# Output projection weights in the query and gate sections, 22 projection units in the first pass, and the V rows of three heads added by VectorE

## The chip, the cores and the metric

The kernel runs on one core of a Trainium2 chip. The metric is device time in microseconds (us) of one execution; less is better. The time before is the median of three runs. One further execution was taken with the hardware profiler, and every row below is from that one.

## The reference, cut to what matters

One layer over 9 tiles of 128 tokens (tile 0 holds 112 zero rows and 16 learned ones, tiles 1 to 8 the sequence), model width 1024, everything in float32:

```python
n = rmsnorm(h, norm_mix_g)
u, vm, o_pre, i_pre, f_pre, qs, ks_, vs = split(n @ w_in)
ym = mlstm_mixer(u, vm, o_pre, i_pre, f_pre, ...)      # chunked recurrence, 4 heads
ys = stick_breaking_mixer(qs, ks_, vs, ...)            # causal over blocks of 128, 8 heads
h = h + concatenate([ym, ys]) @ w_out
n = rmsnorm(h, norm_ffn_g)
# peer_ffn, for each token and each of 8 heads:
q = n @ w_query; s = q . sub_keys                      # two halves, 128 keys each
eidx = the 16 best of the pair sums; g = softmax of them
act = gelu(n . expert_u[eidx])                         # 16 rows of 1024 gathered per head
out = sum over k of (g * act) * expert_v[eidx]         # 16 more rows gathered
h = h + out; out = rmsnorm(h[128:], norm_final_g)
```

## The kernel before, in words

**The two halves of the work.** The mixers need the projections `n @ w_in` of every tile; the feed-forward part needs, for six of the tiles (`PASSES`, tiles 1, 2, 3, 5, 7, 8), 128 gathers of U rows and 128 of V rows each, 0.5 MB a gather. Tiles 4 and 6 (`DENSE`) are done densely at the end, with all expert rows streamed through once.

**The front.** `ITEMS` (lines 133 to 181) is an order written out by hand: pairs of a position and an item, sorted, and walked by every engine in its own program. A *unit* is one tile's projection with one 512-column section of `w_in`; the front does 34 units, each as two halves at positions 2i and 2i+1. In between stand the gate steps of every tile (`raw`, `forget`, `sums`, `rows`, `back`), the mixing of tile 1 (`mix` items, steps 0 to 97), and then the folds, which multiply `w_query` into the sub-keys, the scores of heads 0 to 2 and the choice of experts for head 0.

**The slots.** After the front every engine walks the same numbered slots: slot n holds the n-th dot product of the gathered U rows on VectorE (line 1990), 128 a pass, six passes, from slot 0. `UNIT_SLOTS` (line 185) puts the other 18 units, in four parts, into slots 4 to 84; `FOLD_SLOTS` (line 186) the last 20 of 32 folds. Mixing of tile 2 starts at slot 14: its three key blocks lie in slots 35 to 59, its tail, with `w_out`, from slot 85. Head h of the first pass has slots 16h to 16h+15; its scores are at `SCORES_AT` (slots 20, 36, 52, 68, 84 for heads 3 to 7).

**The gathers.** GpSimd issues them in one order: U row n+16, V row n, U row n+17 and so on (`gather_u`, `gather_v`, lines 1212 to 1243). U rows of the first pass lie in 4 ring slots, later 5 and 6; a gather waits until the dot product of the row that was there is done. V rows lie in 6 ring slots up to element 54, then 7, from 63 on 8, from 92 on 9. They are summed in sets of four by TensorE (`sum_set`, 16 matmuls with the spread weights `lw` into `acc`), set v at slot 4v+20, and a V gather waits for the set that used its ring slot. Heads named in `BY_TOKEN` (line 59; 35 to 46 of 48 before) do it otherwise: `add_row` on VectorE multiplies row e with its weight and adds it to the tile's sum, at slot e+18, and the V gather waits for that addition; the first of each four waits for all four rows.

**Where the weights lie.** `weights` in SBUF has six 2 MB sections (u, ks, qs, v, so, vs, line 119) and the gates. When a section's last unit is done, it is used again. Before: `w_out` (4 MB) goes over u and ks after the unit (8, ks), for tile 1's mixing; when that is done (`mixed`), two quarters of `w_query` go there (`load_w_q(0)`, `(1)`, item `mix 84`); a third goes over qs after (8, qs), a fourth over v after (8, v); `w_out` is loaded a second time over so and vs (`load_w_out(i, 1)`) for the mixing of tile 2 and later. All these are issued by SyncE (SP) in its own order (lines 865 to 880 and 1052 to 1096). A unit's result is taken by ScalarE (`take_unit`, line 1299) into a staging buffer and stored to DRAM by SP (`store_unit`, line 831).

**Names of the prediction's steps.** `store_unit` L831, `load_w_out` L865, `load_w_q` L874, `load_mix` L882, `slot_free` L1190, `gather_u` L1212, `gather_v` L1225, `take_unit` L1299, `make_sp` L1812, `dot` L1976, `add_row` L2003, `project` L2233, `fold` L2251, `sum_set` L2511. L2177 is the helper of all matmuls, L1260 ScalarE's copy, L1643 and L1635 VectorE's two-input operations.

Of the kernel before, what the change touches and what calls it, by code (L numbers as in the profile page):

```python
# [26 lines left out]
D = 1024  # L27
# [31 lines left out]
BY_TOKEN = tuple(range(35, 47))  # L59
# [49 lines left out]
for _R in range(PH, LAST * PH):  # L109
# [4 lines left out]
    while not 3 <= _at % TOPK <= 13:  # L114
# [14 lines left out]
Q_SECTIONS = ("u", "ks", "qs", "v")  # L129
ACC_FOLDS = 24  # L130
# [21 lines left out]
for _T in range(TILES):  # L152
    _at, _by = {0: (0.6, 3), 1: (3.6, 3)}.get(_T, (12.6 + 6 * (_T - 2), 3))
# [19 lines left out]
put(61.5, ("fold", (4, 8)))
put(62.5, ("soft", 0))
put(63.5, ("scores", 1))
put(65.4, ("picks", 0))
put(65.5, ("fold", (8, 12)))
put(66.5, ("scores", 2))
put(68, ("soft", 1))
put(2 * len(UNITS_A) + 5.5, ("load", 2))  # L180
# [12 lines left out]
STAGED = [u for u in UNITS_A + UNITS_B if u[1] in ("v", "so", "vs")]  # L193
# [227 lines left out]
def program(nc, xT, xn_in, w_in, w_gates, w_out, w_queryT, sub_t, mlstm_w, gain_cols,  # L421
            gate_bias, expert_u, expert_v, u_blocks, out):
    with ExitStack() as ctx:
# [23 lines left out]
        w_out_at = [weights[:, i * KC * MIX:i * KC * MIX + KC * D].rearrange("p (k n) -> p k n", k=KC) for i in (0, 4)]  # L447
# [360 lines left out]
        def _(sp):  # L808
# [22 lines left out]
            def store_unit(u):  # L831
# [219 lines left out]
            for kind, what in ITEMS:  # L1051
# [6 lines left out]
                if kind == "unit":  # L1058
# [4 lines left out]
                    if what == (LAST, "qs"):  # L1063
                        load_w_q(2)
# [1601 lines left out]
```

## Time and profile before

| | us |
|---|---|
| median of 3 runs | 3277.95 (3265.51 to 3281.3) |
| the profiled execution's own time | 3280.88 |
| its span, first to last instruction | 3279.1 |
| TensorE busy in the span | 2649.7 (81%) |
| VectorE busy | 2133.0 (65%) |
| GpSimd busy (issuing gathers) | 1624.3 (50%) |
| ScalarE busy | 796.2 (24%) |
| mean granted TensorE clock | 0.882 of full speed |

The profiled execution is 2.9 us above the median, and 1.8 us lie outside its span. An engine's busy share is a mean over stages: the page cuts the span into 40 slices of 82 us, and the windows below into shorter ones. The slot at which the program stands at a time is read from VectorE's dot products: the n-th of them, counted from the first, is slot n.

### The profile page before, as it was taken

Reading aid. Unit: us, or ns where it says so; the run is one execution under the profiler, and the core shown is the slowest. Engines: PE = TensorE matmul, PEld = TensorE weight load, DVE = VectorE, ACT = ScalarE, POOL = GpSimd, SP = SyncE. Lnnn points to the kernel's source line nnn. Section 1 sums busy time; section 2 is a strip of 40 time slices with the busy share of each in tenths; the row PEclk is TensorE's granted clock in tenths of the full one; section 3 lists DMA queues with packets and bytes.
Section 4 is the critical chain, followed back from the end, with each engine's and each line's share of the span. In section 5 each row is a group of like instructions: output and inputs, shape, how many; then the busy total and the mean of one; then the engine's idle time right before and its main releaser. Section 6 shows DMA issues by size and latency. Waiting matters only on the chain.

```text
span 3279.1 us, 36246 instructions
## 1 busy us (share of the span) xinstructions
PE 2649.7 (81%) x12372; PEld 1685.6 (51%) x12372; DVE 2133.0 (65%) x5237; ACT 796.2 (24%) x1766; POOL 1624.3 (50%) x1567
## 2 busy tenths in 40 slices
PE   8999988556667757777767778667799999899998
PEld 6898644224334334444434444344466666566665
DVE  4441565448868668787687787677387765566556
ACT  2232222112213223223133133388011101000001
POOL 0000465565545555554555555776354564455543
PEclk9999999777787778787788878777899999999999
DMA  6103899898979898998898988999999999999997
GB/s 249 45 28 141 268 344 344 337 363 315 357 298 347 314 339 329 356 350 302 313 331 321 365 320 323 365 393 386 359 382 378 375 401 402 377 403 401 401 401 302
DMA packets 339759, 1075.93 MB, mean 328 GB/s; under 512 B 33972, under 2 KB 74104, under 8 KB 338552
## 3 DMA queue, kind: packets, MB, share of 16 engines
q0 software_dynamic: 221184, 805.40, 64.9%
q1 hardware_dynamic: 118392, 268.21, 22.0%
q8 instruction: 100, 1.64, 0.2%
q14 instruction: 83, 0.68, 0.1%
HBM read 1031.13 MB, written 42.35 MB: 327 GB/s over the span
## 4 chain that ended last, share of the span: by engine, by line
PE 60%; issue 12%; DVE 8%; DMA 7%; ACT 5%; another core or an unknown queue 4%; POOL 3%; SPq 0%; DVEq 0%; ACTq 0%; POOLq 0%
PE bank L2177 22%; PE xs_ahead L2177 17%; PE xs L2177 15%; PE acc L2177 6%; DVE work L1990 2%; DMA weights<-u_blocks 2%; DVE work L1635 1%; POOL work L1240 1%; ACT work L1260 1%; DMA work<-expert_u,chosen 1%; POOL work L1220 1%; DMA work<-expert_v,idx_v 1%; DMA out<-y 1%; DVE work L1643 1%
## 5 line engine op out<-in xcount | busy, mean ns | idle before, releaser
L1220 POOL DMA_INDIRECT work<-expert_u,chosen x716 | 770.3, 1076 | 832.5 <-DVE dots L1990 333.0
L1240 POOL DMA_INDIRECT work<-expert_v,idx_v x516 | 522.1, 1012 | 576.8 <-PE acc L2177 382.4
L1990 DVE CUSTOM_DVE_ANT_0 work<-work,xs 128x1024 f32<-128x1024 f32 x420 | 507.4, 1217 | 46.9 <-PE xs_ahead L2177 12.0
L2177 PE MATMUL xs_ahead<-work 64*128 64x128 f32 (+3 forms) x1746 | 427.1, 402 | 100.5 <-ACT weights L1260 44.3
L2177 PE MATMUL bank<-weights 128*128 128x256 f32 x2048 | 472.7, 385 | 40.8 <-DMA weights<-u_blocks 40.2
L2177 PEld LDWEIGHTS bank<-weights 128*128 128x128 f32 x2048 | 394.5, 193 | 149.7 <-issue 77.3
L1990 DVE CUSTOM_DVE_ANT_0 work<-work 128x1024 f32<-128x1024 f32 x296 | 361.5, 1223 | 159.9 <-DMA work<-expert_u,chosen 146.9
L2177 PEld LDWEIGHTS xs_ahead<-work 128*128 128x128 f32 (+1 forms) x1746 | 262.5, 214 | 254.4 <-issue 209.0
L2177 PE MATMUL acc<-work,lw 128*32 128x512 f32 x2064 | 328.2, 691 | 59.4 <-DMA work<-expert_v,idx_v 57.7
L2177 PE MATMUL bank<-weights,n2T 128*128 128x256 f32 x1024 | 278.0, 433 | 91.0 <-ACT lw L1260 50.3
L2177 PEld LDWEIGHTS bank<-weights,n2T 128*128 128x128 f32 x1024 | 222.7, 222 | 158.7 <-issue 122.7
L1635 DVE TENSOR_TENSOR work<-work,weights 128x256 f32<-128x256 f32 x128 | 54.6, 426 | 376.7 <-ACT work L1507 308.1
L1507 ACT ACTIVATE work<-bank 128x256 f32<-128x256 f32 x128 | 49.2, 384 | 863.9 <-PE bank L2177 639.5
L2177 PE MATMUL xs<-work 128*128 128x512 f32 x512 | 240.6, 592 | 0.0
L2177 PE MATMUL xs_ahead<-work,neg_tri 128*128 128x512 f32 (+1 forms) x176 | 127.9, 818 | 102.1 <-issue 54.8
L1635 DVE TENSOR_TENSOR work<-work 128x512 f32<-128x512 f32 (+3 forms) x156 | 125.5, 822 | 103.6 <-PE xs_ahead L2177 62.7
L2177 PE MATMUL xs<-work,weights 128*128 128x128 f32 x1472 | 173.5, 279 | 3.9 <-DMA weights<-w_in 3.9
L2177 PEld LDWEIGHTS acc<-work,lw 128*32 128x32 f32 x2064 | 66.7, 120 | 212.6 <-issue 146.9
L2177 PEld LDWEIGHTS xs<-work,weights 128*128 128x128 f32 x1472 | 170.2, 195 | 6.4 <-DMA weights<-w_in 4.2
L2177 PE MATMUL xs<-weights,work 128*128 128x512 f32 x368 | 169.4, 605 | 0.8 <-ACT weights L1260 0.8
L1240 POOL DMA_INDIRECT work<-expert_v,chosen x112 | 113.4, 1012 | 47.4 <-issue 33.5
L2177 PE MATMUL xs_ahead<-weights,work 128*128 128x512 f32 x256 | 122.1, 629 | 15.2 <-DMA weights<-w_out 10.7
(281 smaller groups left out, 3486.6 us busy)
## 6 DMA issues: line engine op xcount, KB each, us to landing
weights<-u_blocks SPq DMA_DIRECT2D x128, 512.0 KB
work<-expert_v SPq DMA_DIRECT2D x128, 512.0 KB
work<-kv_dram SPq DMA_DIRECT2D x72, 256.0 KB
w_dram<-weights SPq DMA_DIRECT2D x8, 2048.0 KB
weights<-w_dram SPq DMA_DIRECT2D x32, 512.0 KB
weights<-w_in SPq DMA_DIRECT2D x6, 2048.0 KB
work<-expert_u,chosen POOLq DMA_INDIRECT x716
mix_dram<-work SPq DMA_DIRECT2D x34, 256.0 KB, 2.4
```

The costliest lines, as they stand in the source:

```text
L1220: pool.indirect_dma_start(out=slot(s), out_offset=None, in_=expert_u, in_offset=bass.IndirectOffsetOnAxis(ap=chosen[:, G % PICKED_HEADS, k ...
L1240: pool.indirect_dma_start(out=slot(s), out_offset=None, in_=expert_v, in_offset=bass.IndirectOffsetOnAxis(ap=picks, axis=0)).then_inc(v_la ...
L1260: return nc.scalar.activation(out_, in_, ACT.Copy, scale=scale)
L1507: nc.scalar.activation(g_d[j % D_G], bank[6][:, 0:D_TOKENS], ACT.Gelu).then_inc(gelu_d_ready, 1)
L1635: return nc.vector.tensor_tensor(out_, a, b, op)
L1643: return nc.vector.scalar_tensor_tensor(out=out_, in0=a, scalar=s, in1=b, op0=op0, op1=op1)
L1990: nc.vector.tensor_tensor_reduce(slot(s), slot(s), rows, 1.0, 0.0, ALU.mult, ALU.add, dots[:, d:d + 1]).then_inc(dotted, 1)
L2177: return nc.tensor.matmul(out_, lhsT, rhs, start=start, stop=stop, skip_group_check=True)
```

## The change

It moves weights to other sections and units to other places, and names three more heads for `add_row`. What it computes is the same.

- `UNITS_A` loses the units (2, qs) to (8, qs); `UNITS_B` gets them, has its order changed, and `FRONT_B` is 6: the front does 30 units, of them 2v, 3v, 4v, 2qs, 2so, 2vs last, and the slots do 22 (`UNIT_SLOTS`, slots 3 to 81).
- The gate items of tiles 2 to 8 and the `mix` items of tile 1 stand closer: a step of 4.4 and 2.4 positions for 6 and 3, and the mixing in 27 positions for 35.
- The first `w_out` goes over qs and so, right after (1, so). After `mixed` 1 the sections qs and so of `w_in` are loaded again (4 MB that were not loaded before). The quarters of `w_query` go over u and ks right after (8, ks), over v after (8, v) and over qs after (8, qs).
- qs units of tiles 2 to 8 use the common staging buffers.
- Folds 12 to 15 stay where they were; the later 16 move from slots 2 to 11 and 53 to 70 to slots 31 to 44 and 59 to 82. `ACC_FOLDS` is 16.
- `BY_TOKEN` gets heads 1, 2 and 3: 48 V rows of the first pass are added by VectorE at slots 34 to 81, and the sets 4 to 15 are not summed by TensorE.

```diff
-BY_TOKEN = tuple(range(35, 47))
+BY_TOKEN = (1, 2, 3) + tuple(range(35, 47))
...
-           + [(T, n) for T in range(2, TILES) for n in ("u", "ks")] + [(T, "qs") for T in range(2, TILES)])
-UNITS_B = [(int(x[0]), x[1:]) for x in '2v 2so 2vs 3v 3so 3vs 4v 4so 4vs 5v 6v 7v 8v 5so 5vs 6so 6vs 7so 7vs 8so 8vs'.split()]
-FRONT_B = 3
+           + [(T, n) for T in range(2, TILES) for n in ("u", "ks")])
+UNITS_B = [(int(x[0]), x[1:]) for x in '2v 3v 4v 2qs 2so 2vs 3qs 3so 3vs 5v 6v 7v 8v 4qs 4so 4vs 5qs 6qs 7qs 8qs 5so 5vs 6so 6vs 7so 7vs 8so 8vs'.split()]
+FRONT_B = 6
...
-Q_SECTIONS = ("u", "ks", "qs", "v")
-ACC_FOLDS = 24
+Q_SECTIONS = ("u", "ks", "v", "qs")
+W_OUT_IN = (("qs", "so"), ("so", "vs"))
+ACC_FOLDS = 16
...
-    _at, _by = {0: (0.6, 3), 1: (3.6, 3)}.get(_T, (12.6 + 6 * (_T - 2), 3))
+    _at, _by = {0: (0.6, 3), 1: (3.6, 3)}.get(_T, (12.6 + 4.4 * (_T - 2), 2.4))
...
-put(58.3, ("fold", (0, 4)))
-put(59.5, ("scores", 0))
...
+put(50.2, ("fold", (0, 4)))
+put(51.2, ("scores", 0))
...
-UNIT_SLOTS = dict(zip((4, 9, 13, 17, 21, 25) + tuple(range(26, 86, 5)), UNITS_B[FRONT_B:]))
-FOLD_SLOTS = {at: n for n, at in enumerate([-6, -5, -4, -3, 2, 3, 4, 5, 8, 9, 10, 11]
-                                           + [53,54,58,59,64,65,69,70], 12)}
+UNIT_SLOTS = dict(zip((3, 6, 9, 12, 15, 18, 21, 23, 25, 27, 35, 37, 45, 47, 49, 51, 53, 55, 63, 68, 73, 78), UNITS_B[FRONT_B:]))
+FOLD_SLOTS = {at: n for n, at in enumerate([-6, -5, -4, -3, 31, 32, 33, 34, 41, 42, 43, 44]
+                                           + [59, 60, 61, 62, 67, 72, 77, 82], 12)}
...
             def load_w_out(i, again):
 
-                n = (("u", "ks"), ("so", "vs"))[again][i]
-                sp.wait_ge(unit_done, ORDINAL[(LAST, n)])
+                n = W_OUT_IN[again][i]
+                sp.wait_ge(unit_done, ORDINAL[(LAST if again else 1, n)])
...
             def load_w_q(i):
                 n = Q_SECTIONS[i]
                 sp.wait_ge(unit_done, ORDINAL[(LAST, n)])
-                if n in ("u", "ks"):
-                    sp.wait_ge(mixed, 1)
...
-                    if what == (LAST, "ks"):
+                    if what == (1, "so"):
                         load_w_out(0, 0)
                         load_w_out(1, 0)
-                    if what == (LAST, "qs"):
-                        load_w_q(2)
+                    if what == (LAST, "ks"):
+                        load_w_q(0)
+                        load_w_q(1)
...
                 if kind == "mix" and what == 84:
-                    load_w_q(0)
-                    load_w_q(1)
+                    sp.wait_ge(mixed, 1)
+                    for n in W_OUT_IN[0]:
+                        load_section(n)
...
-                    if u == (LAST, "v"):
-                        load_w_q(3)
+                    if u in ((LAST, "v"), (LAST, "qs")):
+                        load_w_q(Q_SECTIONS.index(u[1]))
```

## Rows read from the trace of the kernel before

**Rows 1.** The page: busy tenths in 40 slices of 82 us.

```profile
PE   8999988556667757777767778667799999899998
DVE  4441565448868668787687787677387765566556
DMA  6103899898979898998898988999999999999997
```

**Rows 2.** Windows of 50 us, all engines, with granted clock and DMA share.

```profile
core 0: us, PE busy (x) PEld busy (x) DVE busy (x) ACT busy (x) POOL busy (x), PEclk, DMA share, GB/s
150.00:200.00 50.00, 50.00 (x431) 47.77 (x430) 28.37 (x103) 17.70 (x47) 0.00 (x0) 1.00 0.06 23
...
350.00:400.00 50.00, 50.00 (x220) 31.20 (x223) 31.40 (x87) 15.87 (x31) 19.42 (x20) 1.00 0.81 272
400.00:450.00 50.00, 46.72 (x196) 22.72 (x188) 30.64 (x90) 13.27 (x36) 30.09 (x29) 1.00 0.82 299
450.00:500.00 50.00, 44.37 (x191) 21.51 (x192) 31.08 (x76) 13.87 (x24) 30.97 (x29) 0.97 0.97 369
```

**Rows 3.** VectorE in order of time: the dot products of slots 34, 56, 81 and 128.

```profile
447.87 1.23 DVE L1990 CUSTOM_DVE_ANT_0 work<-work 128x1024 f32<-128x1024 f32 x1 [0.83 <-DMA work<-expert_u,chosen]
...
519.80 1.23 DVE L1990 CUSTOM_DVE_ANT_0 work<-work 128x1024 f32<-128x1024 f32 x1 [1.29 <-DMA work<-expert_u,chosen]
...
620.51 1.23 DVE L1990 CUSTOM_DVE_ANT_0 work<-work 128x1024 f32<-128x1024 f32 x1 [13.04 <-DMA work<-expert_u,chosen]
...
781.33 1.23 DVE L1990 CUSTOM_DVE_ANT_0 work<-work 128x1024 f32<-128x1024 f32 x1 [0.25 <-issue]
```

**Rows 4.** TensorE in order of time: folds, a half, head 0's scores, a unit, a set.

```profile
305.87 3.86 PE L2177 MATMUL acc<-subT,weights 128*128 128x128 f32 x32
309.57 3.74 PE L2177 MATMUL xs<-work,weights 128*128 128x128 f32 x32
313.14 3.62 PE L2177 MATMUL bank<-weights,n2T 128*128 128x256 f32 x16
...
327.44 7.03 PE L2177 MATMUL xs<-weights,work 128*128 128x512 f32 x16
...
428.57 1.92 PE L2177 MATMUL acc<-work,lw 128*32 128x512 f32 x16
```

**Rows 5.** SP's issues in order of time: the load for tile 1's mixing.

```profile
109.42 0.32 SPq L891 DMA_DIRECT2D work<-mix_dram  x1
```

**Rows 6.** TensorE at the first matmul of tile 1's mixing; a window with w_out's load.

```profile
117.18 1.95 PE L2177 MATMUL xs_ahead<-work,w_qk 128*128 128x128 f32 x16
...
250.00:260.00 10.00, 10.00 (x91) 10.00 (x91) 2.31 (x11) 2.99 (x12) 0.00 (x0) 1.00 1.00 377
```

**Rows 7.** A key block of tile 1 in order of time: TensorE, then VectorE, then TensorE.

```profile
184.84 1.71 PE L2177 MATMUL xs_ahead<-work 64*128 64x128 f32 x16
...
190.75 1.29 DVE L1635 TENSOR_TENSOR work<-work,before 128x512 f32<-128x512 f32 x2
...
196.05 1.02 PE L2177 MATMUL xs_ahead<-work,neg_tri 128*128 128x512 f32 x2
```

**Rows 8.** Windows between slots 34, 56 and 82: busy times of all engines.

```profile
447.90:519.80 71.90, 63.38 (x284) 32.20 (x282) 43.52 (x101) 21.49 (x38) 46.39 (x45) 0.98 0.98 374
519.80:623.00 103.20, 73.95 (x299) 33.00 (x300) 48.98 (x131) 19.08 (x35) 57.24 (x58) 0.87 0.85 304
```

**Rows 9.** Groups of lines: additions by token, and the gathers of V rows.

```profile
L1643 DVE SCALAR_TENSOR_TENSOR y<-work,w,y 128x1024 f32<-128x1024 f32 x63 | 81.2, 1288 | 0.1
...
L1240 POOL DMA_INDIRECT work<-expert_v,chosen x112 | 113.4, 1012 | 47.4 <-issue 33.5 <-PE acc L2177 13.9
```

**Rows 10.** Groups of GpSimd's gathers in slots 34 to 80.

```profile
L1240 POOL DMA_INDIRECT work<-expert_v,idx_v x50 | 50.0, 999 | 55.9 <-PE acc L2177 43.8 <-issue 12.2
```

**Rows 11.** GpSimd and VectorE in order of time: U row 37, issue and dot product.

```profile
447.67 0.96 POOL L1220 DMA_INDIRECT work<-expert_u,chosen  x1 [0.30 <-issue]
...
459.18 1.23 DVE L1990 CUSTOM_DVE_ANT_0 work<-work 128x1024 f32<-128x1024 f32 x1 [4.03 <-DMA work<-expert_u,chosen]
```

**Rows 12.** SP and TensorE in order of time: the second w_out and its reader.

```profile
636.51 0.43 SPq L870 DMA_DIRECT2D weights<-w_out  x1
...
653.54 5.65 PE L2177 MATMUL xs_ahead<-weights,work 128*128 128x512 f32 x8 [10.74 <-DMA weights<-w_out]
```

**Rows 13.** A window of the dense part, at the highest rate.

```profile
2900.00:3000.00 100.00, 100.00 (x348) 65.91 (x347) 60.17 (x86) 5.97 (x17) 53.00 (x46) 1.00 1.03 402
```

More of the change, by code:

```diff
@@ L167 @@
 put(21.1, ("load", 1))
-for _m, _at in ((0, 22), (3, 22.5), (5, 23.5), (6, 24), (7, 25), (9, 27), (11, 28), (14, 30), (15, 31), (18, 32), (19, 34), (20, 35), (21, 36), (23, 36.8), (25, 38), (26, 38.5), (29, 40), (30, 40.5), (33, 42), (34, 42.5), (37, 44), (38, 44.5), (71, 46), (75, 48), (76, 49), (77, 51.5), (79, 52), (81, 52.5), (83, 53), (84, 53.5), (92, 55), (93, 56), (97, 57)):
+for _m, _at in ((0, 21.8), (3, 22.2), (5, 23.0), (6, 23.4), (7, 24.2), (9, 25.8), (11, 26.6), (14, 28.2), (15, 29.0), (18, 29.8), (19, 31.4), (20, 32.2), (21, 33.0), (23, 33.64), (25, 34.6), (26, 35.0), (29, 36.2), (30, 36.6), (33, 37.8), (34, 38.2), (37, 39.4), (38, 39.8), (71, 41), (75, 42.7), (76, 43.4), (77, 44), (79, 44.4), (81, 44.8), (83, 45.2), (84, 45.6), (92, 47), (93, 48), (97, 49)):
     put(_at + 0.3, ("mix", _m))
-put(57.8, ("rows1", 1))
-put(58.3, ("fold", (0, 4)))
-put(59.5, ("scores", 0))
[L173 to L180, printed above, removed]
+put(49.8, ("rows1", 1))
+put(50.2, ("fold", (0, 4)))
+put(51.2, ("scores", 0))
+put(53, ("fold", (4, 8)))
+put(54, ("soft", 0))
+put(55, ("scores", 1))
+put(57.2, ("picks", 0))
+put(57.3, ("fold", (8, 12)))
+put(58.3, ("scores", 2))
+put(59.6, ("soft", 1))
+put(2 * (len(UNITS_A) + FRONT_B) - 0.5, ("load", 2))
 ITEMS = [x for _, x in sorted(FRONT, key=lambda f: f[0])]
 MIX_STEPS = [x[1] for x in ITEMS if x[0] == "mix"] + [TAIL_AT + AHEAD_AT]
-UNIT_SLOTS = dict(zip((4, 9, 13, 17, 21, 25) + tuple(range(26, 86, 5)), UNITS_B[FRONT_B:]))
-FOLD_SLOTS = {at: n for n, at in enumerate([-6, -5, -4, -3, 2, 3, 4, 5, 8, 9, 10, 11]
-                                           + [53,54,58,59,64,65,69,70], 12)}
+UNIT_SLOTS = dict(zip((3, 6, 9, 12, 15, 18, 21, 23, 25, 27, 35, 37, 45, 47, 49, 51, 53, 55, 63, 68, 73, 78), UNITS_B[FRONT_B:]))
+FOLD_SLOTS = {at: n for n, at in enumerate([-6, -5, -4, -3, 31, 32, 33, 34, 41, 42, 43, 44]
+                                           + [59, 60, 61, 62, 67, 72, 77, 82], 12)}
 LATE = sorted([(at, 0, ("unit", u)) for at, u in UNIT_SLOTS.items()] + [(at, 1, ("fold", n)) for at, n in FOLD_SLOTS.items() if n >= ACC_FOLDS])
@@ L192 @@
     ORDINAL[_u] = 1 + len(ORDINAL)
-STAGED = [u for u in UNITS_A + UNITS_B if u[1] in ("v", "so", "vs")]
+STAGED = [u for u in UNITS_A + UNITS_B if u[1] in ("v", "so", "vs") or u[1] == "qs" and u[0] > 1]
 GATE_STEPS = ("raw", "sums", "rows", "back")
@@ L842, in store_unit @@
                         k_stored, 16)
-                elif n == "qs":
+                elif n == "qs" and T == 1:
                     sp.dma_start(mix_dram[T][:, 3 * MIX:4 * MIX].rearrange("p (c t) -> p c t", c=4),
@@ L857, in all_stored @@
                 wait(sp, k_stored, 16 * (T + 1))
-                wait(sp, q_stored, 16 * T)
+                wait(sp, q_stored, 16 * min(T, 1))
             def store_top(T):
@@ L1309, in take_unit @@
                     copy(k_stage[T % 2], src4).then_inc(unit_taken, 1)
-                elif n == "qs":
-                    wait(act, q_stored, 16 * (T - 1))
+                elif n == "qs" and T == 1:
                     copy(q_stage[T % 2], src4, SD ** -0.5).then_inc(unit_taken, 1)
@@ L2237, in project @@
                 if part == 0:
-                    pe.wait_ge(w_landed[n], 16)
+                    pe.wait_ge(w_landed[n], 32 if n in W_OUT_IN[0] and T > 1 else 16)
                     pe.wait_ge(n_ready, T + 1)
@@ L2400, in f @@
                     for k in range(k0, k0 + 4):
-                        last = mm(bank[4 + n][:, :], yT[:, k, :], w_out_at[min(T, 2) - 1][:, k, n * 512:(n + 1) * 512], k == 0,
+                        last = mm(bank[4 + n][:, :], yT[:, k, :], w_out_at[min(T, 2) - 1][k // 4][:, k % 4, n * 512:(n + 1) * 512], k == 0,
                                   k == KC - 1)
```

15 lines of the change are left out of this document (9 added, 6 removed).

## The prediction

> **What bounds the kernel now.** I read the page's slices first [rows 1]. TensorE is at 8 to 9 tenths in the first seven slices while the DMA engines, after the first loads, are nearly idle until the fourth; from then on the DMA engines stand at 8 to 9 tenths to the end, and VectorE at 4 to 8. So there are two stages with different limits. The 50 us windows [rows 2] make the first exact: TensorE is busy 50.00 of 50 us at 150 and at 350 us, 46.72 from 400, 44.37 from 450, with the clock at 1.00 and 0.97. The front and the slots up to some 500 us are TensorE's. Nothing removed from another engine shortens them, and TensorE work taken out of them shortens them one for one.
>
> Slots are dated by the dot products [rows 3]: slot 34 at 447.87, slot 56 at 519.80, slot 81 at 620.51, slot 128 at 781.33. From slot 56 on a slot takes 3.6 us, (781.3 - 519.8)/72. Two gathers of 0.5 MB are 1.05 MB, 2.6 us at the 402 GB/s of a window late in the run [rows 13]; the first pass is above this floor, with a DMA share of 0.85 between slots 56 and 82 [rows 8]. What holds it there is in the gathers' group [rows 10]: in slots 34 to 80 GpSimd sits 43.8 us waiting for TensorE's `acc` sets before V gathers, and the U gathers queue behind these. After the first pass the change touches nothing, and every step is tied to a slot; what is won or lost by slot 128 is still there at the end.
>
> **Part 1, the front.** Head 0's scores come after halves 0 to 59 before and 0 to 51 after: 8 halves fewer. A half is 3.65 us: the next operation starts 3.57 after it, 309.57 to 313.14, and a whole unit takes 7.3 (ks, qs, u) or 7.0 (v, so, vs) [rows 4]. 8 x 3.65 = **-29.2 us** at the scores.
>
> Two things give back. First, `w_out` (4.2 MB) is now issued just ahead of tile 1's mixing load, on the same SP queue. The load goes out at 109.4 [rows 5], and the first matmul that needs it starts at 117.2; a weight load moves 377 GB/s [rows 6], so 4.2 MB are 11.1 us from about 107.5, and the 1 MB behind them lands near 123. TensorE would wait some 5 us: **+5** (ends: 0, if the queue lets the small loads through, and +8).
>
> Second, tile 1's mixing has fewer halves between its steps. At a key block the z matmuls end at 186.5, VectorE's last operand is ready at 192.0, and TensorE uses it at 196.05 [rows 7], 4 us late for want of nothing. After, one half and one set of raw gates (5.6 us) stand in that gap instead of two halves, with a convolution ahead on VectorE, so about 1 us is left to wait. I see three such places (the first scores of the mixer, this one, the turn of the output): **+4** (ends 0 and +10). Reloading qs and so (4.2 MB) and the two quarters of `w_query` (4.2 MB) falls in a stretch where the DMA engines are idle: 8.4 MB at 377 GB/s are 22 us, and head 0's first fold comes about 20 us after the first of them is issued, needing only the first three loads (17 us). Nothing, and +3 if that cover is short. Sum at the scores: -20.
>
> **Part 2, from the scores to slot 56, TensorE's sum.** Before: 4 units in the front (28.3), 12 units in slots 4 to 54 (84.0), 22 folds at 0.96 (21.1), 9 sets at 1.9 (17.1): 150.5. After: 4 units (28.3), 6 qs units (43.8), 11 others (77.0), a part of the one in slot 55 (1.8), 20 folds (19.2), 4 sets (7.6): 177.7 [rows 4]. So **+27**: nearly all that the front gave is due again before slot 56, the densest stretch being slots 45 to 58, with six units. Against it stand TensorE's idle times: 3.3 of the 50 us from 400, 5.6 of those from 450 [rows 2], 8.5 of the 71.9 us between slots 34 and 56 [rows 8]. They are waits in the chains of tile 2's mixing and for V rows; with more units between the steps and fewer sets I take **-8** (ends 0 and -12). At slot 56: -20 + 27 - 8 = about -1.
>
> VectorE has to keep up. Between slots 34 and 56 it is busy 43.5 us [rows 8], and 22 additions at 1.29 [rows 9] make it 71.9, against about 82 us that TensorE's sum leaves: covered, but without it they would fill the stretch as long as it was.
>
> **Part 3, slots 56 to 82.** Before, 103.2 us [rows 8]. TensorE has two units and six sets less here and is not the bound (74 of 103). VectorE: 49.0 + 26 x 1.29 = 82.5. DMA: 304 GB/s for 103.2 us are 31.4 MB, 78 us at 402. V slots now come free by VectorE's own additions, so the 43.8 us of waiting [rows 10] no longer stand between a late set and the next U row; such a wait is behind the 13.0 us that slot 81 stood [rows 3]. Floors of 82.5 and 78 can't be met by engines that wait for each other; I take 90: **-13** (ends 0 and -20).
>
> **Part 4, the second w_out.** Its second half is issued at 636.5 and TensorE stands 10.7 us for it at 653.5 [rows 12]. The last units end 3 slots sooner, about 10 us: most of the wait goes. It held the sets, through them the V slots; between 0 and 10.7 I take **-5**, since the gathers were partly ahead.
>
> The removed turns and spreads of three heads are under 2 us, on engines with room. GpSimd issues as many gathers as before.
>
> **What a page says against it.** A gather by token takes GpSimd 1012 ns while VectorE does the additions, which read two SBUF operands [rows 9]; a gather for a set takes 999 [rows 10]. So an addition doesn't hold the gather's issue. The Trainium skill, SBUF — State Buffer, "SBUF: two separate sides", says that a VectorE operation with two SBUF inputs and a GpSimd operation that reads SBUF lock each other out of a shared port pair for the whole instruction. By that rule the gathers would wait for additions; the trace's durations don't show it.
>
> **Sum.** -1 - 13 - 5 = -19; the terms are good to a few us each, and I write -18. Against the profiled execution 3280.9 - 18 = 3262.9; it stands 2.9 above the median, so 3278 - 18 = **3260**.
>
> **Rivals.** (a) *The debt eats it.* TensorE's sum is paid in slots 45 to 58 and slots 56 to 82 don't run faster, since the DMA engines, at 0.98 between slots 34 and 56 [rows 8], have the stall somewhere else. For it: TensorE's own balance up to slot 56 is -2 before any stall. Against it: the 43.8 us of V waits are real and their cause goes. -1 to -4: 3275.
> (b) *V waits were the bound from slot 34 on.* Then slots 34 to 82 run at VectorE's floor of 71.9 + 82.5 and some: 160 for 175.1. At slot 34 the balance is -20 + 10.8 (three more units of 21.6 less 4 folds and part of a unit, with rows 4) = -9; with -15, -5 for w_out and 5 to 8 less idle: -36, 3242. For it: VectorE's waits for U rows shrink. Against: TensorE's sum for slots 45 to 58, some 59 us for 13 slots, stands in its way.
> (c) *Slower: VectorE waits for V rows.* Place: `add_row` at each fourth row, slots 34 to 73, while V has 6 slots. Row e+3 can be gathered only when row e-3 is added; from there to the addition of e VectorE has three dot products, two additions and 2 us of other work, 8.5 us. The gather needs 0.3 + 0.94 and its landing. U row 37 was issued by 448.6 and used at 459.2 [rows 11], 10.6 us. With that each of ten sets stalls VectorE 3.3 us, and while tile 2's mixing runs VectorE and TensorE wait for each other, so it comes on top of both: slots 34 to 56 take 82 + 18, 56 to 82 take 90 + 15, 205 for 175; with -9 at slot 34, and -4 for w_out, +17: 3295. It decides from a landing of about 9 us on; below 7.3 there is no stall. Against: 10.6 us was with the DMA engines fully loaded, and VectorE's pace unloads them.
> (d) *The page's rule holds here.* A gather waits out an addition: 2 x (1.0 + 0.3) + 2 x 1.29 = 5.2 us a slot for GpSimd, for 48 slots 249 us instead of 175: +74, less 9 at slot 34 and 5 for w_out, 3338. The 1012 ns speak against it.
>
> **How the numbers follow.** Chances: forecast 0.45, (a) 0.22, (b) 0.17, (c) 0.13, (d) 0.03. A measurement of this kernel can tell about 0.5%, 16 us, from no change. The forecast lies just beyond that; its terms (front ends, idle, part 3) spread it some 12 us either way, and I put 0.30 of its 0.45 beyond 16 us. Faster: 0.30 + 0.17 + 0.02 of (a) = 0.49. Slower: 0.12 of (c) and 0.03 of (d) = 0.15. Same: 0.36. The range leaves out the lower third of (b), the upper half of (c), and (d): 3236 to 3290. Faster and no change hold most of the chance; the forecast's own range is 3248 to 3272.
>
> **What would show it.** Head 0's scores at about 293 us instead of 313; a TensorE wait of some 5 us at the first mixing matmul, named after `m_top` or another tile of that load; TensorE at full in the windows up to slot 56, and slot 56 at 515 to 522; slots 56 to 82 in about 90 us, GpSimd's wait for `acc` sets gone from slots 34 to 80, replaced by short ones for VectorE's additions; no wait of TensorE for w_out after tile 2. It is wrong if slot 34 is not ahead of 443, if VectorE's additions show idle time before them for `expert_v` beyond 10 us in total, or if slots after 128 run at another pace than before.

## The result and the profile after

The change makes the kernel slower: 3295.76 us (median of 35 runs, 3278.58 to 3313.19) against 3276.39 us for the kernel before on the same chip, a ratio of 1.0056, 95% interval 1.0043 to 1.0070: some 18 us. One of the 35 executions of the kernel before took 6168.45 us, which the median doesn't feel. The prediction said 3260, range 3236 to 3290. The profiled execution has a span of 3291.3 us, 12.2 more than before.

The slots are dated as in [rows 3], by VectorE's dot products, here those of slots 34, 56, 57, 73, 81 and 128 of the kernel after; the columns are start, duration, engine, operation, and in brackets the idle time just before and what ended it:

```profile
448.39 1.22 DVE L1993 CUSTOM_DVE_ANT_0 work<-work 128x1024 f32<-128x1024 f32 x1 [1.24 <-DMA work<-expert_u,chosen]
...
529.67 1.27 DVE L1993 CUSTOM_DVE_ANT_0 work<-work 128x1024 f32<-128x1024 f32 x1
...
545.15 1.23 DVE L1993 CUSTOM_DVE_ANT_0 work<-work 128x1024 f32<-128x1024 f32 x1 [11.40 <-PE xs_ahead L2180]
...
605.33 1.23 DVE L1993 CUSTOM_DVE_ANT_0 work<-work 128x1024 f32<-128x1024 f32 x1 [10.22 <-DMA work<-expert_u,chosen]
...
644.72 1.23 DVE L1993 CUSTOM_DVE_ANT_0 work<-work 128x1024 f32<-128x1024 f32 x1 [11.60 <-DMA work<-expert_u,chosen]
...
801.18 1.23 DVE L1993 CUSTOM_DVE_ANT_0 work<-work 128x1024 f32<-128x1024 f32 x1 [0.26 <-DVE rest L1877]
```

Slot 34 is no sooner than before (448.39 against 447.87), slot 56 is 9.9 us late, slot 57 20.0, slot 128 19.8. All of the loss is there by slot 57, in this one execution. The same count for every slot of interest and every kernel that follows, one profiled execution each, in us against the kernel before:

```
slot          0    17    31    34    45    56    57    60    72    82   100   128   767
before    335.8 380.6 439.6 447.9 484.7 519.8 525.1 537.8 576.1 623.0 678.5 781.3 3253.3
after     -18.9 -14.5   1.9   0.5   6.5   9.9  20.0  18.4  15.0  24.5  21.1  19.8  12.1
e1        -18.4 -11.3   2.5   1.2  10.8  20.3  28.2  29.3  29.5  29.6  26.0  27.1  22.8
e2          3.1   0.0   0.6   1.6   8.6   9.1   8.1   6.6   3.1   4.3   2.6   2.6  -4.3
e3          1.9   1.8   1.8   2.1   0.5   1.2   1.2   0.6   2.0 -10.1  -9.3 -24.3 -21.6
e4        -10.8  -6.7   9.2   8.7  15.2  18.1  28.7  27.1  23.6  11.1   5.5  -7.2  -7.5
e5        -18.2 -14.1   0.9   1.8   7.9  14.4  13.8  12.3   9.2  17.9  15.0   2.0  -8.3
e6        -16.3 -11.5   1.8   3.3  10.1  13.1  23.6  22.0  18.7   5.0  -0.5  -6.3  -8.1
e7          4.3   2.2   3.7   3.4   9.6   9.3   8.3   6.8   3.0  -8.0  -9.9 -22.4 -30.0
e8        -20.3 -13.2  -1.4   0.7   7.7  20.4  28.2  29.3  28.0  17.1  14.2  -0.8  -2.3
e9        -19.3 -15.0 -15.0 -15.8  -9.6  -5.8   3.9   2.4  -0.7   9.0   1.4  -6.0  -2.4
e10         1.6   1.7   2.3   1.3  -0.8   2.3   1.6   1.2   3.7  -9.8  -6.4 -10.4 -14.5
```

After slot 128 all kernels do the same work and single executions still drift apart by up to about 15 us, so the last column is a sample of one; the medians of the timed runs decide there. Two rows stand for executions far from their kernel's median: that of e1 is 16 us above it, that of e5 19 us below.

**The page's slices** of after, against [rows 1]: in the seventh and eighth slice (494 to 658 us) VectorE goes from 5 and 4 tenths to 7 and 6, and in the eighth it is now above TensorE, which falls from 5 to 4.

```profile
PE   8999988455666757767777777566799999999998
...
DVE  4443577657868757787687787677377765556565
...
DMA  6204698798989988998998989999999999999997
```

**The front**, in 50 us windows (columns as in [rows 2]), and some of its 5 us windows, the first three around the start of w_out's load:

```profile
core 0: us, PE busy (x) PEld busy (x) DVE busy (x) ACT busy (x) POOL busy (x), PEclk, DMA share, GB/s
50.00:100.00 50.00, 46.70 (x210) 29.59 (x209) 25.44 (x71) 14.08 (x36) 0.00 (x0) 0.93 0.17 56
100.00:150.00 50.00, 45.42 (x318) 40.14 (x317) 20.60 (x76) 12.31 (x32) 0.00 (x0) 0.93 0.38 133
150.00:200.00 50.00, 46.97 (x388) 44.79 (x387) 28.03 (x103) 19.04 (x53) 0.00 (x0) 0.97 0.06 22
200.00:250.00 50.00, 50.00 (x396) 44.80 (x395) 18.69 (x68) 15.87 (x37) 0.00 (x0) 0.97 0.10 34
...
105.00:110.00 5.00, 3.15 (x14) 1.82 (x12) 2.23 (x4) 4.32 (x10) 0.00 (x0) 0.94 0.06 20
110.00:115.00 5.00, 5.00 (x24) 4.98 (x24) 2.45 (x11) 0.00 (x0) 0.00 (x0) 0.50 0.96 256
115.00:120.00 5.00, 5.00 (x42) 5.00 (x41) 0.00 (x0) 0.00 (x0) 0.00 (x0) 0.87 1.02 417
...
125.00:130.00 5.00, 3.93 (x36) 3.74 (x35) 2.10 (x8) 2.58 (x6) 0.00 (x0) 1.00 0.44 140
...
230.00:235.00 5.00, 5.00 (x32) 4.89 (x32) 2.14 (x10) 1.48 (x7) 0.00 (x0) 0.73 0.35 114
```

TensorE's waits between 60 and 340 us; the columns after the colon are us in total, times, longest:

```profile
PE xs_ahead L2329 <- DVE work L1643: 3.0, 1, 3.0
PE acc L2180 <- DVE work L1656: 1.9, 1, 1.9
PE xs_ahead L2180 <- ACT work L1262: 1.7, 1, 1.7
PE xs_ahead L2180 <- DMA m_top<-top_dram: 1.1, 1, 1.1
PE acc L2180 <- ACT weights L1262: 0.7, 1, 0.7
PE acc L2180 <- DMA weights<-w_queryT: 0.5, 1, 0.5
```

The 0.7 us lies behind head 0's scores, so 8.2 us of these waits are ahead of them. TensorE in order of time at head 0's scores:

```profile
299.51 3.62 PE L2180 MATMUL bank<-weights,n2T 128*128 128x256 f32 x16
```

They end at 303.1, 13.6 us sooner than the 316.8 of before (313.14 + 3.62 [rows 4]).

**Slots 34 to 56 and 56 to 82**, as in [rows 8]: 81.3 us for 71.9 and 117.8 for 103.2.

```profile
448.40:529.70 81.30, 70.78 (x448) 58.53 (x447) 68.97 (x123) 21.82 (x39) 53.74 (x47) 0.94 0.94 335
529.70:647.50 117.80, 66.93 (x209) 34.05 (x209) 79.19 (x157) 20.97 (x36) 57.94 (x55) 0.77 0.77 285
```

In the second, TensorE is busy 7.0 us less than before, VectorE 79.2 us, and the DMA share falls from 0.85 to 0.77: no engine is full, so the engines wait for each other. GpSimd's groups between slots 34 and 82 (count, busy us, mean ns, idle before and what ended it), to hold against [rows 10]:

```profile
L1222 POOL DMA_INDIRECT work<-expert_u,chosen x51 | 55.9, 1096 | 16.7 <-issue 15.2 <-PE xs L2180 1.5
L1242 POOL DMA_INDIRECT work<-expert_v,chosen x44 | 51.3, 1167 | 51.2 <-DVE y L1646 41.9 <-issue 9.3
L1242 POOL DMA_INDIRECT work<-expert_v,idx_v x6 | 5.6, 940 | 19.8 <-DVE y L1646 18.3 <-issue 1.5
```

The 43.8 us that GpSimd waited for TensorE's `acc` sets have not gone. They are now 60.2 us of waiting for VectorE's additions, and two waits make nearly half of it, in GpSimd's order of time the gathers of V rows 56 and 64:

```profile
593.78 0.94 POOL L1242 DMA_INDIRECT work<-expert_v,chosen  x1 [10.31 <-DVE y L1646]
...
633.39 0.94 POOL L1242 DMA_INDIRECT work<-expert_v,idx_v  x1 [18.31 <-DVE y L1646]
```

Behind each, in GpSimd's order, is the U row of slot 73 and of slot 81, and the dot products of these two slots are the ones with 10.2 and 11.6 us of idle time above.

### The profile page after: what moved, and what is told of

Same layout as the page of the kernel before. It is cut to its first block, busy times and chain, and to the rows that moved or that the text cites. A ratio compares the mean times of both kernels' runs of the same rounds, so it can differ in the third digit from the quotient of the medians.

```text
span 3291.3 us, 35871 instructions
## 1 busy us (share of the span) xinstructions
PE 2633.6 (80%) x12171; PEld 1687.7 (51%) x12171; DVE 2187.1 (66%) x5276; ACT 795.0 (24%) x1760; POOL 1636.1 (50%) x1567
## 4 chain that ended last, share of the span: by engine, by line
PE 54%; DVE 12%; issue 11%; DMA 10%; ACT 5%; another core or an unknown queue 4%; POOL 2%; SPq 1%; DVEq 0%; ACTq 0%; POOLq 0%
PE bank L2180 20%; PE xs_ahead L2180 16%; PE xs L2180 14%; DMA weights<-u_blocks 5%; PE acc L2180 4%; DVE work L1993 4%; DVE work L1638 2%; ACT work L1262 1%; POOL work L1222 1%; DVE work L1646 1%; POOL work L1242 1%; DVE y L1646 1%; DMA m_top<-top_dram 1%; SPq L215 1%
## 5 line engine op out<-in xcount | busy, mean ns | idle before, releaser
L1222 POOL DMA_INDIRECT work<-expert_u,chosen x716 | 779.9, 1089 | 821.5 <-DVE dots L1993 336.0
L1242 POOL DMA_INDIRECT work<-expert_v,idx_v x468 | 469.1, 1002 | 533.0 <-PE acc L2180 338.0
L2180 PE MATMUL acc<-work,lw 128*32 128x512 f32 x1872 | 306.8, 707 | 50.5 <-DMA work<-expert_v,idx_v 47.2
L1242 POOL DMA_INDIRECT work<-expert_v,chosen x160 | 169.7, 1061 | 100.3 <-issue 43.8
L2180 PE MATMUL xs<-work,weights 128*128 128x128 f32 x1472 | 182.5, 286 | 6.4 <-DMA weights<-w_in 3.7
L2180 PEld LDWEIGHTS xs<-work,weights 128*128 128x128 f32 x1472 | 177.8, 201 | 12.6 <-issue 8.2
L1646 DVE SCALAR_TENSOR_TENSOR y<-work,w,y 128x1024 f32<-128x1024 f32 x111 | 142.7, 1286 | 16.0 <-DMA work<-expert_v,chosen 15.8
```

The source lines that it names most:

```text
L1222: pool.indirect_dma_start(out=slot(s), out_offset=None, in_=expert_u, in_offset=bass.IndirectOffsetOnAxis(ap=chosen[:, G % PICKED_HEADS, k ...
L1242: pool.indirect_dma_start(out=slot(s), out_offset=None, in_=expert_v, in_offset=bass.IndirectOffsetOnAxis(ap=picks, axis=0)).then_inc(v_la ...
L1646: return nc.vector.scalar_tensor_tensor(out=out_, in0=a, scalar=s, in1=b, op0=op0, op1=op1)
L2180: return nc.tensor.matmul(out_, lhsT, rhs, start=start, stop=stop, skip_group_check=True)
```

## The experiments

Ratios are to the kernel before on the same chip, with a 95% interval. "Ring" is one table. A V row goes to the slot that its place in the list gives: row e to `list[(e - start) % len(list)]`:

```python
V_RINGS = [(0, [8, 9, 10, 11, 14, 15]), (55, [6, 8, 9, 10, 11, 14, 15]), (63, [7, 6, 8, 9, 10, 11, 14, 15]),
           (92, [28, 7, 6, 8, 9, 10, 11, 14, 15]),
```

Row 54 goes to slot 8 (54 % 6 = 0), row 55 to the new slot 6, and row 56 to slot 8 again: two rows after row 54. Row 62 goes to slot 6, row 63 to the new slot 7, row 64 to slot 6 again. Whoever sums row 54 does so at slot 72 (the set of rows 52 to 55 at slot 4 x 13 + 20, or the addition at 54 + 18), and row 62 at slot 80. So V row 56, which follows U row 72 in the order of the gathers, waits for slot 72, and U row 73 queues behind it; V row 64 waits for slot 80, and U row 81 queues behind it. That holds for sets and additions alike. It is tested below against the prediction's reading, that late sets of TensorE were the cause.

**e1: the change without its additions.** Units and weights as after, V rows of heads 1 to 3 summed by TensorE.

```diff
-BY_TOKEN = (1, 2, 3) + tuple(range(35, 47))
+BY_TOKEN = tuple(range(35, 47))
```

> The changed kernel with heads 1 to 3 summed by TensorE again (12 sets back on TensorE, 48 additions off VectorE). Theory T, TensorE's debt: the units in slots 45 to 58 set the pace up to slot 57, so 12 sets of 1.9 us more make it slower still: ratio to before 1.007 to 1.012, slot 57 still stands more than 10 us. Theory A, the additions: VectorE stalls on them and with it the V gathers, so without them the kernel is as fast as before or faster: 0.995 to 1.000. Theory W, the front's own cost: neither; near 1.005.

Measured: 3287.39 us, 1.0041 (1.0014 to 1.0068), outside the ranges of theory T and theory A and nearest to W, though slot 57 stands 13.3 us as T had it. By slot 56 it is 20.3 us behind, 10 more than after. Between slots 45 and 57 GpSimd waits 15.0 us for two sets; in slots 57 to 72 it stays within 1.3 us of before, where after wins 5.0; in 72 to 82 it stays level, where after loses 9.5. Most of the loss is in the units and weights, then, and the additions take from one stretch what they give to the next.

**e2: the kernel before with the additions alone.**

```diff
-BY_TOKEN = tuple(range(35, 47))
+BY_TOKEN = (1, 2, 3) + tuple(range(35, 47))
```

> The kernel before, with the V rows of heads 1 to 3 added by VectorE and nothing else changed. Theory A: slower by what the change lost, 1.004 to 1.008 (12 to 25 us), with the loss in slots 34 to 82. Theory T: faster, 0.993 to 0.998, since TensorE loses 22 us of sets where it is nearly full and the V gathers no longer wait for it.

Measured: 3273.74 us, 0.9987 (0.9959 to 1.0015), in neither theory's range. 48 rows taken off TensorE change nothing that the interval can tell, where the prediction's part 3 built its 13 us mainly on them. GpSimd's waits for V slots between slots 34 and 82 are 38.9 us, for VectorE's additions, where before has 43.8 for sets.

**e3 and e4: the ring repaired, in before and in after.** A slot that was just filled comes last in the new list, so between rows 55 and 623 a row's slot is a new one or was filled 7 to 9 rows earlier. e3 is before with it, e4 is after with it.

```diff
-... (55, [6, 8, 9, 10, 11, 14, 15]), (63, [7, 6, 8, 9, 10, 11, 14, 15]),
-           (92, [28, 7, 6, 8, 9, 10, 11, 14, 15]),
+... (55, [6, 9, 10, 11, 14, 15, 8]), (63, [7, 9, 10, 11, 14, 15, 8, 6]),
+           (92, [28, 15, 8, 6, 7, 9, 10, 11, 14]),
...
-           (624, [16, 17, 18, 19, 20, 21, 22, 23, 28, 7, 6, 8, 9, 10, 11, 14, 15])]
+           (624, [16, 17, 18, 19, 20, 21, 22, 23, 15, 8, 6, 7, 9, 10, 11, 14, 28])]
```

> The kernel before, with the V ring's order after each enlargement changed so that no V row goes into a slot that was used two rows before (rows 56 and 64 did; now 7 and 8 rows before). If the stands of 10.2 and 14.3 us at slots 73 and 81 come from this order, both go: slots 72 to 82 take some 30 us instead of 47, and the kernel is faster by 10 to 18 us, ratio 0.995 to 0.997. If they come from late sets or a full DMA queue, the stands stay and the ratio is 1.000.

> The changed kernel with the same repair of the V ring's order. If the order is the cause: the stands of 14.2 and 14.0 us at slots 73 and 81 go, ratio to the kernel before 0.998 to 1.002, and the excess at slot 82 over the kernel before falls from 24 to 0 to 5 us. If the additions themselves hold the V gathers there, the stands shrink by less than 5 us and the ratio stays above 1.004.

Measured: e3 3257.77 us, 0.9940 (0.9912 to 0.9967); e4 3265.39 us, 0.9953 (0.9928 to 0.9978). In before the dot product of slot 73 starts 10.2 us and that of slot 81 14.3 us after the one ahead, in after 14.2 and 14.0; in e3 and e4 neither is over 5. e3 wins 12.1 us between slots 72 and 82, e4 12.5 (against a loss of 9.5 in after). Slots 56 to 82 take 91.9 us in e3, for 103.2. Both ratios are better than was expected, and in e4 the excess at slot 82 is 11.1 us, not 0 to 5; that execution was 28.7 us late at slot 57, where after's was 20.0. GpSimd's waits for `acc` sets in the kernel before between 567 and 624 us, then the same line in e3:

```profile
POOL work L1240 <- PE acc L2177: 16.0, 2, 8.8
```

```profile
POOL work L1240 <- PE acc L2177: 4.8, 3, 2.0
```

The sets that were waited for ran when they were due. These are sets 13 and 15 of the kernel before, the ones of rows 52 to 55 and 60 to 63:

```profile
577.30 1.93 PE L2177 MATMUL acc<-work,lw 128*32 128x512 f32 x16
...
605.73 1.92 PE L2177 MATMUL acc<-work,lw 128*32 128x512 f32 x16
```

Their slots are 72 and 80, whose dot products start at 576.10 and 606.24. TensorE's sets were not late, then; the slot was reused too soon.

**e10: the same repair at elements 55 and 63 alone, in before.** The first line of e3's diff, without the lists from 92 and 624.

> The kernel before, with the V ring's order repaired only at rows 55 and 63; the list from row 92 on is the old one (rows 93 to 97 then go into slots used 6 to 10 rows before instead of 9). If only the two reuses after 2 rows cost: as the whole repair up to slot 100 (9 us sooner than before) and as the kernel before from there, so it ends at -9 to -12 us, ratio 0.996 to 0.998. If the whole of the repair's gain, with the stand of 10.5 us at slot 116, comes from them: 0.994.

Measured: 3260.94 us, 0.9946 (0.9918 to 0.9973), as e3 within both intervals. The two lists at 55 and 63 carry at least most of the gain: up to slot 82 they have all of it (9.8 us of 10.1), but the interval also holds the 0.996 of the first expectation, and at slot 128 this execution is 10.4 us ahead where e3's is 24.3. A stand of 10.5 us at slot 116 in before stays in e10 (11.0) and in e6 (10.2), and is not in e3, e4, e7 nor e8, and neither in e5 and e9, which have the old list: its cause isn't settled.

**e7 and e8: the additions on a repaired ring.** e7 is before with the ring and with heads 1 to 3 by token; e8 is after with the ring and without them.

```diff
 e7: before, ring as in e3, and
-BY_TOKEN = tuple(range(35, 47))
+BY_TOKEN = (1, 2, 3) + tuple(range(35, 47))
 e8: after, ring as in e3, and
-BY_TOKEN = (1, 2, 3) + tuple(range(35, 47))
+BY_TOKEN = tuple(range(35, 47))
```

> The kernel before with the V ring's order repaired and heads 1 to 3 added by VectorE. If the additions are worth something once the order no longer stands in their way, this beats the repair alone (0.994): 0.990 to 0.992. If they only move work, 0.993 to 0.995. If they cost, above 0.996.

> The changed kernel with the V ring's order repaired and heads 1 to 3 summed by TensorE: the moved weights and units alone, without the additions. Theory T: TensorE gets 22 us of sets back where it is full, so it is slower than with the additions (0.995): 0.998 to 1.002. If the additions don't matter, 0.995.

Measured: e7 3258.76 us, 0.9947 (0.9920 to 0.9973), against e3's 0.9940; e8 3280.38 us, 1.0003 (0.9978 to 1.0028), against e4's 0.9953. Additions are worth nothing that the intervals could tell where the units lie as before. With the units of the change they are worth 0.005, some 16 us, once the ring is right: there TensorE is short in slots 45 to 57, and without the sets of [rows 4] it is less so (61.0 us for these slots in e8, 53.9 in e4). The two were timed beside different runs of the kernel before, and their intervals just touch. With the old ring this gain isn't seen (after 1.0056 against e1's 1.0041).

**e6: the first w_out issued after tile 1's mixing load.** e4 with the four megabytes behind the small load on SP's queue.

```diff
-                    if what == (1, "so"):
-                        load_w_out(0, 0)
-                        load_w_out(1, 0)
...
                     if what >= 1:
                         load_kv(what, 0)
+                    if what == 1:
+                        load_w_out(0, 0)
+                        load_w_out(1, 0)
```

> The changed kernel with the V ring's order repaired, and w_out's first load issued behind tile 1's mixing load instead of ahead of it. If TensorE's wait of 5 to 6 us near 120 us and the lower clock after it come from that order, both go: TensorE busy 50 of 50 us from 100 to 150 us, slot 0 at 311 to 314 us instead of 317 to 325, ratio to the kernel before 0.991 to 0.994. If the wait is for something else, no change against the repair alone: 0.995.

Measured: 3265.56 us, 0.9950 (0.9928 to 0.9971), the same as e4. Of TensorE's waits in the window 100 to 150 us two stay,

```profile
PE acc L2180 <- DVE work L1656: 1.9, 1, 1.9
...
PE xs_ahead L2180 <- ACT work L1262: 1.7, 1, 1.7
```

and the one for `m_top` (1.1 us) is gone, but slot 0 doesn't come sooner by more than two executions differ (-16.3 here, -18.9 after, -10.8 in e4). The granted clock of that window is 0.86, 0.93 in after. In the six executions with w_out ahead of that load (after, e1, e4, e5, e8, e9) the wait is 0.7 to 2.7 us, the longest in e4. So the queueing costs TensorE one to three microseconds, not five.

It isn't that the queue lets small loads through. The 32 KB load of `lead_k` is issued right behind that of `m_top`, and from issue to landing (us, the last number) it took, first in before and then in after:

```profile
lead_k<-kv_dram SPq DMA_DIRECT2D x1, 32.0 KB, 5.1
```

```profile
lead_k<-kv_dram SPq DMA_DIRECT2D x1, 32.0 KB, 11.2
```

In e4 it took 11.3 us, in e6 5.8. The loads were even later than the prediction had them (TensorE's wait for `m_top` ends at 127.9, against "near 123"), but TensorE came to its first mixing matmul only at 126.8, 9.6 us later than in the kernel before, where the prediction had it there at 117.2.

**e5 and e9: units made thin.** After, with six units that multiply only the first and the last of the eight parts of the model width: in e5 those of slots 45 to 55, in e9 those of slots 3 to 18.

```diff
-                        for k in range(KC):
+                        for k in ((0, KC - 1) if u in THIN else range(KC)):
...
+THIN = [UNIT_SLOTS[at] for at in (45, 47, 49, 51, 53, 55)]      (e9: 3, 6, 9, 12, 15, 18)
```

> The changed kernel, in which the six units of slots 45, 47, 49, 51, 53 and 55 leave out 6 of 8 parts of their sum over the width (some 31 us of TensorE's 42), so what they store isn't the projection. Theory T, TensorE's debt up to slot 57: the stands of 9.9 and 15.5 us at slots 55 and 57 shrink to those of the kernel before (2.5 and 5.3) or less, slot 60 comes 20 to 30 us sooner than in the changed kernel, and the ratio to the kernel before is 0.996 to 0.999. If the mixing's own chain through VectorE's additions makes the stands, they stay above 7 us each and the ratio stays above 1.003.

> The changed kernel, in which the six units of slots 3, 6, 9, 12, 15 and 18 (3qs, 3so, 3vs, 5v, 6v, 7v) leave out 6 of 8 parts of their sum over the width, some 32 us of TensorE's 43 us, so what they store isn't the projection. Theory T in the narrower form that is left (TensorE's balance up to slot 31 sets the pace, the six units of slots 45 to 55 added only 6 us): slot 31 comes 20 to 30 us sooner than in the changed kernel, the stand of 16 us at slot 18 goes below 5, and some 15 to 25 us of it are still there at slot 128, ratio to the kernel before 0.998 to 1.001. If the slots up to 31 are set by something else (the gathers' latency with 4 and 6 ring slots), slot 31 comes less than 8 us sooner.

A unit keeps a quarter of its 7.0 to 7.3 us [rows 4], so each kernel has about 32 us less TensorE work. Measured: e5 3291.80 us, 1.0033 (1.0013 to 1.0053); e9 3279.06 us, 1.0001 (0.9972 to 1.0030). After's 1.0056 less these is 0.0023, 8 us, for e5, which is within the intervals, and 0.0055, 18 us, for e9, which is not.

In e9 the gain is there at slot 31 (16.9 us sooner than after, between the two expectations), at 57 (16.1) and at 82 (15.5), and in the timed runs: up to slot 31 the program follows TensorE for a good part, and what is owed there is paid to the end. About half of the 32 us was covered by something else even there, and the stand at slot 18 is 8.1 us, as before (8.6), for 16.0 in after. In e5 the gain is 6.2 us at slot 57, 6.1 at slot 60, where 20 to 30 were expected, and 6.6 at slot 82; the stand at slot 57 is gone (4.7 us), that at slot 55 hardly smaller (8.6 for 9.9). The dot product of slot 57, first of e4, whose units are those of after, then of e5:

```profile
553.80 1.23 DVE L1993 CUSTOM_DVE_ANT_0 work<-work 128x1024 f32<-128x1024 f32 x1 [11.84 <-PE xs_ahead L2180]
```

```profile
538.98 1.22 DVE L1994 CUSTOM_DVE_ANT_0 work<-work 128x1024 f32<-128x1024 f32 x1 [0.67 <-PE xs_ahead L2181]
```

VectorE's 11 us wait for TensorE goes, as e5 was to show, but with TensorE at 28.87 of 46.4 us between slots 45 and 57 that stretch is still 5.9 us longer than before. TensorE now waits there for VectorE (14.6 us in two waits, in the mixing of tile 2), VectorE for rows of V (4.9) and U (3.1). Slots 45 to 57 lost 13.5 us, and thin units give 7.6 back; the rest is a chain of waits between both engines and the gathers that no experiment took apart.

## Why the prediction was wrong

**What bounds the kernel.** Right for the front and the slots to 57 (e9, and TensorE busy 49.30 of 53.9 us between slots 45 and 57 of after). Wrong from slot 56 on: "what holds it there is in the gathers' group" was read in the right row and given to the wrong cause. Two of the prediction's own signs of being wrong are there: slot 34 is at 448.39, not ahead of 443, and VectorE's additions waited 15.8 us for `expert_v`, more than 10.

**Part 1, -20 at the scores; measured -13.6.** Eight halves went, 29.2 us. TensorE's waits up to the scores are 8.2 us, where 9 were put down; but w_out is 1.1 of them, not 5, and the mixing's chains and gates 6.6, not 4, the rest being 0.5 for w_query. The 5 of w_out rested on TensorE being at its first mixing matmul at 117.2; it came there at 126.8. The other 7 us are a term that the sum didn't have: TensorE took longer over the same work. From 50 us to the end of the scores it is busy 241.73 us after and 263.53 before, 21.8 less where 29.2 were taken out. The granted clock gives the same 7 us. From 50 to 250 us it is 0.93, 0.93, 0.97 and 0.97 after, against 0.97, 0.97, 1.00 and 1.00 before: 50 x (0.07 + 0.07 + 0.03 + 0.03) = 10 us not granted against 3.

Where the clock fell is only in part behind the new waits. TensorE, busy 3.15 of the 5 us from 105, is granted 0.50 (the lower level, 1.2 GHz) from 110 to 115 while its queue is full again; the same window is at 0.50 in e6, e8 and e9, at 0.66 in e4 and at 0.67 in e1 and e5, and at 1.00 before, which has no wait there. That is some 3.4 us not granted from 105 to 120, behind a wait of 1.9, and another 1.7 from 180 to 185, behind the wait of 3.0. But the waits of 1.1 and 1.7 us between 125 and 140 were followed by 1.00, and from 230 to 235 the clock was at 0.73 after 45 us without any wait. Before has such a fall too, 0.69 from 130 to 135. The last 2 us of the difference lie between 55 and 65 us, where e3, whose front is that of before, has them as well. So about 5 of the 7 us come behind waits that the change brought; no run tested this by itself. The front also varies with the same instructions: e4's scores end 5.4 us sooner than before, after's 13.6. Reloading the sections cost nothing seen beyond the 0.5.

**Part 2, -1 at slot 56; measured +9.9, and +20.0 at slot 57.** From the scores to slot 34 the balance of +10.8 came as +14.1 (2 to 3 us of it waits for ScalarE). From slot 34 to slot 56 the text had 16.2 us more work less 8 us of idle time won back; TensorE was busy 70.78 us, 7.4 more, and idle 10.5 instead of 8.5. The rest of the work came just after the dot product of slot 56: four short pairs of matmuls of tile 2's mixing, which the following dot products wait for, stand behind one and a half units.

```profile
529.54 7.10 PE L2180 MATMUL xs<-weights,work 128*128 128x512 f32 x16 [0.78 <-ACT work L1318]
...
537.42 3.67 PE L2180 MATMUL xs<-weights,work 128*128 128x512 f32 x8 [0.78 <-ACT work L1262]
541.02 1.03 PE L2180 MATMUL xs_ahead<-work,neg_tri 16*16 16x512 f32 x2
```

This is TensorE in after in order of time; VectorE waits 11.4 us for the last of these four, and GpSimd 10.0 us for VectorE. So two steps failed: "-8 of idle" (it was +2), and that all the work due by slot 56 was counted as done there. Of the 11 us by which slot 56 missed the forecast, 6.4 had come in with part 1. A sum of TensorE's work up to a slot says nothing of what short matmul stands behind it at the boundary. VectorE's sums were good: 71.9 us forecast against 69.0 for slots 34 to 56, 82.5 against 79.2 for 56 to 82. The "about 82 us" that the text set beside the first of them is 80 by its own terms (71.9 + 16.2 - 8); the stretch took 81.3.

**Part 3, -13; measured +14.6. The step that failed most.** The prediction wrote that V slots come free by VectorE's own additions, "so the 43.8 us of waiting no longer stand between a late set and the next U row". That step is wrong. The sets were on time, and 60.2 us of waiting for additions took the place of the 43.8. Rows 56 and 64 waited for slots filled two rows earlier, the addition at the same slot number frees them no sooner, and the ring's repair alone takes both stands away (e3, e10): e3 has its slots 56 to 82 in 91.9 us, near the 90 that the forecast gave, by another cause and without an addition: that the two sizes agree is luck. The two waits are 10.3 and 18.3 us in after. Of the +14.6, 10.1 are slot 57; slots 57 to 72 won 5.0 and slots 72 to 82 lost 9.5, where e1, without the additions, lost 0.1, and e4, with them on the repaired ring, won 12.5.

**Part 4, -5; measured -5.5** (slot 88 is 25.3 us behind, slot 128 19.8). No wait of TensorE for the second w_out is in the trace of after, and the 10.74 us of [rows 12] are gone. That these make the 5.5 isn't shown: e2, in which w_out lies as before, wins 4.4 between the same slots.

**The page's rule.** The prediction set 1012 ns for a gather by token against 999 for one of a set and concluded that an addition doesn't hold a gather's issue. Those are two means over different stretches, and they hide what single rows show. Two pairs follow, VectorE's operation and then GpSimd's gather, first a dot product of before and a U gather, then an addition of after and a V gather:

```profile
473.25 1.22 DVE L1990 CUSTOM_DVE_ANT_0 work<-work 128x1024 f32<-128x1024 f32 x1
...
473.39 1.90 POOL L1220 DMA_INDIRECT work<-expert_u,chosen  x1 [0.30 <-issue]
```

```profile
530.88 1.27 DVE L1646 SCALAR_TENSOR_TENSOR y<-work,w,y 128x1024 f32<-128x1024 f32 x1
...
530.93 2.03 POOL L1242 DMA_INDIRECT work<-expert_v,chosen  x1 [0.30 <-issue]
```

Each gather ends 0.8 us after VectorE's operation. In before, from slot 34 to 82, 29 gathers begin inside a dot product: 28 of them end 0.79 to 0.84 us after it, having taken 0.94 to 1.95 us, and the other began 0.01 us into it and took 0.94. In after 30 begin inside a dot product or an addition: 23 end 0.79 to 0.84 us after it, the other seven began in its first 0.06 us and took 0.94. Of the gathers that begin elsewhere, 74 of 76 in before and 66 of 71 in after take less than 1 us. Both operations read all their inputs from SBUF. The Trainium skill, SBUF — State Buffer, "SBUF: two separate sides", has a VectorE operation with two SBUF inputs and a GpSimd operation that reads SBUF lock each other out for a whole instruction, whichever starts first. By that rule a gather that begins inside such an operation waits for its end, and the trace agrees: it waits for the rest of it, up to 1.1 us here.

The price is small all the same, since most gathers begin elsewhere. Over what 0.94 us each would make, GpSimd's gathers of slots 34 to 82 took 8.8 us more in before, 17.9 in after, 23.3 in e2 and 16.9 in e3, which has no addition there but more gathers that begin inside dot products (37 for 29); its groups are

```profile
L1220 POOL DMA_INDIRECT work<-expert_u,chosen x50 | 56.3, 1126 | 15.2 <-issue 15.2
L1240 POOL DMA_INDIRECT work<-expert_v,idx_v x50 | 54.6, 1091 | 38.1 <-PE acc L2177 25.3 <-issue 12.8
```

Rival (d) had the mechanism right and its price wrong: it let every gather wait out a whole addition, 2.6 us a slot, where after's gathers pay 0.2 us a slot more than before's.

**The rivals.** (a) was nearest in kind: the debt ate the front's gain, and e9 shows it. Its 3275 still took the front and the idle time as forecast, and slots 56 to 82 as before. (b) fell with its premise. (c), VectorE waiting for V rows, is there and small: 15.8 us in six waits between 420 and 620 us, the longest 6.3 between slots 45 and 57, not 33 in ten; e7 shows that the additions cost nothing that can be told with it. (d) fell by its size, not by its rule. The sum by medians: units and weights 1.0041 (e1), additions +0.0015 on top of them, within the intervals. With a right ring the two parts together are worth nothing that the intervals could tell: 0.9953 (e4) against 0.9940 (e3).

**A version that beats both.** e3 is before with four lists reordered: 3257.77 us, 0.994 of the kernel before and about 38 us below the kernel after.

## What to carry to other kernels

When an engine waits for a buffer, ask how many items ago that buffer was filled, before asking why its reader is late: the releaser that a trace names is the last link, and a ring that grows by putting the new slot first and starting its list over reuses the newest old slot after two items. Work that is moved must be laid out against the short operations that others wait for, not only summed up to a boundary; and where TensorE is the bound, read the granted clock behind each wait as well as the wait. Two means that agree don't show that two operations leave each other alone; set single rows of both side by side.

## What the runs showed of the hardware

- An idle time of 1.9 us in a stretch where TensorE was otherwise busy was followed by a window of 5 us at a granted clock of 0.50 to 0.67 in all seven executions that have it. Waits of 1.1 and 1.7 us between 125 and 140 us of after were followed by 1.00, and the clock fell to 0.73 at 230 us of after and 0.69 at 130 us of before with no wait ahead of it.
- A gather of 128 rows took GpSimd 0.94 us to issue, and when it began inside a 1.23 us dot product or a 1.28 us addition of VectorE it ended 0.79 to 0.84 us after that operation (28 of 29 in before, 23 of 30 in after, the others having begun within 0.06 us of its start).
- A 32 KB load issued on SP's queue behind 4.2 MB of weights landed 11.2 us after its issue (11.3 in e4), and 5.1 in before and 5.8 in e6, where the weights aren't ahead of it. Moving the weights behind it changed the time by nothing that could be told (e6 against e4).
